# Key block means from accumulator outputs of the key scales, two instructions of 256 columns in place of one of 512

## What was changed

Each `knorm` becomes two instructions of 256 columns, one a block, each of which also writes the sum of its output into one column of a new tile KMF (two buffers, by the parity of p). The second of the two signals `kt_ok`. The eight additions of `means` are gone; its two scalings read KMF. What `means` waits for stays as it was, as do all other orders.

```diff
+            KMF = [sb("KMF%d" % i, [128, 4, 2]) for i in range(2)]
...
-                        e.scalar_tensor_tensor(out=KT[p % 2][:, c, :], in0=bank("K", p, c)[:], scalar=GK[:, 0:1], in1=SQR[c % 2][:], op0=ALU.mult, op1=ALU.mult).then_inc(kt_ok, 1)
+                        for b in range(2):
+                            half = slice(b * 256, (b + 1) * 256)
+                            ins = e.scalar_tensor_tensor(out=KT[p % 2][:, c, half], in0=bank("K", p, c)[:, half], scalar=GK[:, 0:1], in1=SQR[c % 2][:, half],
+                                                         op0=ALU.mult, op1=ALU.mult, accum_out=KMF[p % 2][:, c, b:b + 1])
+                            if b == 0:
+                                d.put(ins)
+                        ins.then_inc(kt_ok, 1)
...
-                        kv = KT[p % 2][:].rearrange("p c (b n) -> p (c b) n", b=2)
-                        o.need(o.put(e.tensor_tensor(out=KP[:], in0=kv[:, :, 0:128], in1=kv[:, :, 128:256], op=ALU.add)))
-                        w = 64
-                        while w >= 1:
-                            o.need(o.put(e.tensor_tensor(out=KP[:, :, 0:w], in0=KP[:, :, 0:w], in1=KP[:, :, w:2 * w], op=ALU.add)))
-                            w //= 2
...
-                            e.tensor_scalar(out=KM[rows, :, s, 2 * p:2 * p + 2], in0=KP[rows, :, 0].rearrange("p (c b) -> p c b", b=2), scalar1=1.0 / 256, scalar2=None, op0=ALU.mult).then_inc(km_ok, 1)
+                            e.tensor_scalar(out=KM[rows, :, s, 2 * p:2 * p + 2], in0=KMF[p % 2][rows, :, :], scalar1=1.0 / 256, scalar2=None, op0=ALU.mult).then_inc(km_ok, 1)
```

## The computation

```python
h = rmsnorm(x, norm1_g) * (1.0 + sc1) + sh1
q, k, v, xr, gr = split(h @ w_in, [512, 1024, 1536, 2048])
q = rmsnorm(q.reshape(B, S, 8, 64), q_norm_g)
k = rmsnorm(k.reshape(B, S, 8, 64), k_norm_g)
# attention by blocks of 256 keys; each query chooses its 3 best past blocks
k_mean = mean(k_blk.astype(float32), axis=3)       # one mean key a block and head
gate = einsum('bhsd,bhnd->bhsn', q, k_mean)
# ... masked softmax attention over the own block and the three chosen ones
# the other 512 channels: causal conv of width 4, gates, a linear recurrence, times gelu(gr)
mix = concat(rmsnorm(lru), rmsnorm(attn));  x = x + g1 * (mix @ w_out)
```

## Where the time went without the edit

| | |
|---|---|
| median of 2 runs | 3234.9 us (3143.66 and 3326.14) |
| the profiled execution | 3145.82 us |
| span of its slowest core (core 6) | 3143.5 us |
| spans of the 8 cores | 3120.1 to 3143.5 us |
| busy over the span, TensorE / ScalarE / VectorE / GpSimd | 86% / 73% / 53% / 22% |
| phase 1 ends at about | 880 us |
| phase 2 ends at about | 2000 us |

### One profiled run, no edit

The page is one execution under the profiler, slowest core; times in us unless marked ns, Lnnn a source line. Parts: engine busy times, 40 slices in busy tenths (PEclk is TensorE's granted clock), DMA queues, the critical chain, the costliest instruction groups (busy, mean ns, idle before and its releaser), DMA issues. The chain is left out here.

```text
span 3143.5 us, 75869 instructions; the slowest of 8 cores (3120.1 to 3143.5 us)
## 1 busy us (share of the span) xinstructions
PE 2716.3 (86%) x25945; PEld 1797.5 (57%) x26151; DVE 1665.9 (53%) x3846; ACT 2308.0 (73%) x3398; POOL 696.5 (22%) x830
## 2 busy tenths in 40 slices
PE   6877777777629999999999899599999999999998
PEld 2444433444326666666666666366666666666665
DVE  2777878778714233312211113366666666666665
ACT  1888988888629899999999999355555555555554
POOL 0334344343300010111100001022222222222222
PEclk8789999999859999999999999799999999999999
DMA  9322332221162323345221113202111111111100
GB/s 280 110 86 71 88 86 64 91 75 49 33 126 86 80 81 90 119 112 140 77 47 27 30 50 110 69 23 70 38 38 38 38 38 38 61 52 38 38 15 28
DMA packets 156226, 222.59 MB, mean 71 GB/s; under 512 B 11344, under 2 KB 120528, under 8 KB 154512
## 3 DMA queue, kind: packets, MB, share of 16 engines
q1 hardware_dynamic: 149056, 208.33, 23.4%
q0 software_dynamic: 4352, 8.46, 1.0%
q10 hardware_dynamic: 2448, 0.94, 0.1%
HBM read 165.14 MB, written 52.58 MB: 69 GB/s over the span
## 5 line engine op out<-in xcount | busy, mean ns | idle before, releaser
L1249 ACT ACTIVATE PP<-SB 128x1024 bf16<-128x1024 f32 (+1 forms) x1104 | 1008.7, 1102 | 58.9 <-PE SB L1190 42.8
L1596 ACT ACTIVATE ACC<-PU,FCB,FCW 128x256 f32<-128x256 f32 x704 | 394.8, 563 | 519.7 <-PE PU L1505 518.0
L1505 PE MATMUL PU<-HT,WUP 128*128 128x258 bf16 x5632 | 718.6, 274 | 13.5 <-DVE ACC L1678 6.7
L1505 PEld LDWEIGHTS PU<-HT,WUP 128*128 128x128 bf16 x5632 | 537.6, 98 | 210.0 <-issue 61.0
L1190 PE MATMUL SB<-HEAD 96*128 96x256 bf16 x4096 | 640.7, 276 | 10.3 <-issue 10.3
L1673 DVE SCALAR_TENSOR_TENSOR ACC<-PU,FCW,ACC 128x256 f32<-128x256 f32 x704 | 339.5, 483 | 353.6 <-ACT ACC L1596 353.1
L1223 PE MATMUL OB<-HEAD,PP 128*128 128x65 bf16 x8576 | 450.8, 194 | 38.6 <-issue 7.3
L1223 PEld LDWEIGHTS OB<-HEAD,PP 128*128 128x128 bf16 x8576 | 361.2, 98 | 195.9 <-issue 180.2
L1750 POOL TENSOR_TENSOR ACTT<-ACC 128x256 bf16<-128x256 f32 x352 | 256.6, 729 | 855.4 <-ACT ACC L1600 853.0
L1276 DVE RECIPROCAL RD<-OB 128x2 f32<-128x2 f32 x128 | 21.7, 170 | 659.9 <-PE OB L1223 659.6
L1190 PEld LDWEIGHTS SB<-HEAD 96*128 96x128 bf16 x4096 | 329.6, 98 | 40.3 <-issue 8.4
(11 more groups left out here) (200 smaller groups left out, 3126.8 us busy)
## 6 DMA issues: line engine op xcount, KB each, us to landing
X<-xs SPq DMA_DIRECT2D x16, 2048.0 KB, 11.9
STG<-w_up SPq DMA_DIRECT2D x22, 1024.0 KB, 5.5
STG<-w_ada SPq DMA_DIRECT2D x16, 1024.0 KB, 7.3
XD<-xs SPq DMA_DIRECT2D x16, 1024.0 KB, 7.1
out<-XD SPq DMA_DIRECT2D x16, 1024.0 KB, 4.8
STG<-w_down SPq DMA_DIRECT2D x11, 1024.0 KB, 5.0
GT<-w_in SPq DMA_DIRECT2D x8, 1024.0 KB, 14.0
KT_s<-KT SPq DMA_DIRECT2D x16, 512.0 KB, 2.9
```

The costliest lines, as they stand in the source:

```text
L1249: e.activation(out=PP[n % 4][:, 0:w], in_=SB[n % 3][:, 0:w], func=AF.Exp, scale=0.125).then_inc(p_ok, 1)
L1505: ins = e.matmul(PU[n % 3][:, 0:258], lhsT=WUP[:, kc, lo:lo + 128], rhs=HT3[q % 2][:, kc, :], start=kc == 0, stop=kc == 7)
L1596: e.activation(out=ACC[k % 3][:, half, :], in_=PU[n % 3][:, 0:256], func=AF.Identity, scale=FCW[:, mm, 0:1], bias=FCB[:, mm:mm + 1]).then_ ...
```

## Forecast, written ahead of the run

A chain across engines, with VectorE's stretch from `qnorm` 1 through the convolution on it, was taken to set phase 1's period; -11.0 (convolution) + 1.5 (period 15) = -9.5 us on 3145.8 gave 3136, range 3113 to 3160.

## On the chip

New time over old: 0.9962, so close to no change.

| | before | after |
|---|---|---|
| the profiled execution | 3145.82 us | 3132.74 us |
| span of its slowest core (core 6) | 3143.5 us | 3130.6 us |
| median of all runs (16 and 17) | 3148.12 us | 3135.58 us |
| ratio to before, interval 95% | | 0.9962 [0.9949, 0.9974] |

Both medians take in executions in which the cores of a die ran slower at a lower clock; the ratios leave these out. The change takes 12 us, 0.4%, less than the 2% that count as a difference, and more than the interval. The forecast was 3136, summed from the profiled execution of before: -9.5 us. From one profiled execution to the other it is -13.1 us.

A forecast was written before the change was run, and what follows sets the result against it.

The forecast's parts named there:

- the sum: Whole kernel: -11.0 us from the convolution and +1.5 us in period 15 make -9.5 us on 3145.8, giving 3136.
- What bounds: Phase 1: a chain across engines sets the period; VectorE's stretch from `qnorm` 1 through the convolution is on it.
- First half of the convolution, -0.73 us a period: VectorE's first six convolution instructions: 4.79 to 4.06 us without GpSimd's reads, -11.0 us over 15 periods.
- Second half, "I take 0": VectorE's second convolution half, 6.83 us: earlier GpSimd casts might gain or lose up to 0.6 us a period; counted as 0.
- The halves, +0.38 us a tile: Each split `knorm` takes 1.13 against 0.75 us, hidden in VectorE's waits for ScalarE except in period 15, +1.5 us.
- The clock "mixed as before": TensorE at value tile 3: about 8 of 14 periods at the low clock, as before the change.
- low-clock rival: TensorE runs value tile 3 at 1.2 GHz in all periods: +10 us, 3146; chance 0.07.
- (a) the contention moves: `scaled` and the casts come sooner and block other VectorE instructions as the additions did: no gain, 3147; chance 0.12.
- (b) dear halves: Each accumulating `knorm` half costs 0.75 us, a tile 0.92 more, so `qnorm` 1 is late: 3151; chance 0.08.

The follow-up runs named there:

- `writes_only`: The changed kernel with eight GpSimd fills, which read nothing, where the eight additions stood; ratio to before 0.9974 [0.9946, 1.0002].
- `fill_after`: The changed kernel with twelve unused matmuls in TensorE's idle stretch before gate R2; ratio to before 0.9966 [0.9953, 0.998].

## Review

### Why the prediction came out

The time, 3136 against 3135.6, is right, the sum less so: four of its steps missed, and that their errors cancel is luck. Between the two profiled executions, and the sum started from the first of them, the change is -13.1 us where the sum has -9.5.

- **What bounds.** Right. A microsecond taken from VectorE's second stretch came out of the period at the same clock, and `qnorm` 1 waits for ScalarE still.
- **First half of the convolution, -0.73 us a period.** Right to 0.01 us: 4.79 became 4.06, in all periods from 1 on (period 3 had 4.31 before), and `writes_only` shows that it is the reads.
- **Second half, "I take 0".** Wrong, the largest miss. It fell by 0.66 us, more than the 0.6 given as the far bound, in nearly all periods: some 9 us. I had seen that the casts might fall beside `ht_evac`, and priced it at nothing instead of placing them: first half over 0.7 us sooner, `ht_evac` 1 us long, two casts of 1.5 us in all.
- **`mixed`.** Not in the sum. Its copy of the state (line 830) takes 0.16 us and took 0.28, another 0.12 us a period. The three make 0.73 + 0.66 + 0.12 = 1.5, the difference at an even clock.
- **The halves, +0.38 us a tile.** Mis-sized: +0.14. I added durations, where starts count: the next instruction starts with the accumulator read, 0.40 us behind the half's start. All of it was hidden as forecast, except in period 15. There the forecast had +1.5 and nothing for scan 3. The trace has the reverse: the halves cost 0.14 or 0.15 a tile in plain sight, scan 3 falls from 2.44 us to 1.27, and from the first `knorm` to the convolution it is 13.9 us where it was 14.8.
- **The clock "mixed as before".** Wrong. The low-clock rival, given 0.07, is nearly what happened: 11 low periods of 14 in place of 8, and on other cores also more. Its price, 1.64 us a period, was nearly right: after the change the wait is 2.10 us low and 0.40 high, 1.70 apart. That is 5 us back on core 6.
- **Sum.** About -1.5 x 14 = -21 us and +5 by the clock make -16; from the first convolution of period 1 to that of period 15 the trace has -16.5. Behind it +1.5, whose cause stays open: there the convolution's second half is 2.8 us shorter, but what follows waits for ScalarE. With +0.4 ahead of period 1 it is -14.6 for phase 1.
- **Rivals.** (a) the contention moves: it did the opposite for the casts, while `scaled` blocks one instruction for 2.1 us as before. (b) dear halves: refuted, 0.48 us a half, not 0.75.

### What to carry to other kernels

Before you call an idle engine's work free, look at what it reads: here 10 us of additions on an engine that was three quarters idle cost another one 1.5 us in each period. When an engine's program gets shorter, place each of its next instructions anew against the other engine's timeline; their order decides as much as their number. And where TensorE waits in a period, price the clock behind each wait: a gain elsewhere can change which tiles run at 1.2 GHz. Runs with the waits filled, before and after, show the gain itself.

### What the hardware showed that was not expected

- Two instructions of 256 columns with accumulator reads (0.81 us to the next start) are only 0.14 us dearer than one of 512 without (0.67): the read, 0.08 us, lies under the start of the next instruction.
- A GpSimd instruction that reads SBUF and a VectorE instruction with two SBUF operands hold each other up, in both directions and by unequal amounts: `scaled` of 2.88 us beside the convolution makes one instruction 2.84 us where others take 0.74, and takes 2.37 itself when alone; a cast of about 0.8 us makes one 1.06 to 1.10. GpSimd fills beside the same instructions cost them nothing (0.75 each). Beside the fills the two small copies ahead of `mixed` show 0.57 and 0.52 us, not 0.16, but what stands behind them starts no later.
- Behind idle stretches of TensorE of 2.6 to 3.2 us these traces show the low clock in some periods and not in others of the same length: in the changed kernel, at 3.0 us, period 3 stayed at 1.00 and period 9 fell to 0.50; before gate I3, at 2.6 us, the kernel before stayed at 1.00 (core 2, periods 1 to 12) and `fill_after` fell to 0.50 (core 1, periods 1 to 13). Which ones fall was not settled; filling the stretches ended it.
